# Hybrid HGRN2, pooling and expert kernel: scores among the gate projection, biases by row groups, down bias once

### Which function is being tuned?

```python
x = x + jnp.concatenate([o_rec, o_pool], axis=-1) @ w_out[l]
h = rmsnorm(x, norm2_g[l])
...
top_logit, top_e = lax.top_k(logits, TOP_K)
gate = jax.nn.softmax(top_logit, axis=-1)
...
def expert_block(args):
    xb, e = args
    gt = jnp.minimum(xb @ w_g[e] + b_g[e], SWIGLU_LIMIT)
    up = jnp.clip(xb @ w_u[e] + b_u[e], -SWIGLU_LIMIT, SWIGLU_LIMIT)
    act = (up + 1.0) * (gt * jax.nn.sigmoid(SWIGLU_ALPHA * gt))
    return act @ w_d[e] + b_d[e]
...
ys = ys * row_gate.astype(ys.dtype)[:, None]
out = jax.ops.segment_sum(ys, row_tok, num_segments=N + 1)[:N]
...
return rmsnorm(x, norm_f_g)
```

### What was edited?

Four of the nine score groups of the recurrence, which stood ahead of the gate projection, go between its matmuls. The one-hot matrix now has four groups of 32 rows, one for each half of the gate bias and of the up bias, and the four matmuls of a pair go to four row groups and four banks, in the down product of the pair before. The down bias leaves the pairs: gates times down biases is added to x once, ahead of the first pair, with four transposes, a copy on ScalarE, four matmuls and four additions on VectorE. The gather for the next pair stands behind the up product and not between its third and fourth quarter. The last norm's gain is put in two row groups, into banks 6 and 7.

```diff
-            for m, name in enumerate(("b_gate", "b_up", "b_down")):
-                dma(bias[m * E:(m + 1) * E, :], A[name][0], "bias_in")
+            for q in range(4):
+                r = slice(q % NH * HALF, (q % NH + 1) * HALF)
+                dma(bias[q * E:(q + 1) * E, 0:HALF], A[("b_gate", "b_up")[q // NH]][0, :, r], "bias_in")
+                dma(bias[q * E:(q + 1) * E, HALF:D], A["b_down"][0, :, r], "down_bias_in")
...
                     for c in range(KC):
                         if c == KC - 1 and t == T - 1:
                             ins.then_inc(ring_read, 1)
+                        if (t, c) in between:
+                            score(between[t, c])
                         ins = mm(bank[t][:], hT[:, c, t * P:(t + 1) * P], w[:, c, :], c == 0, c == KC - 1)
...
-            for n in range(5, 9):
-                score(n)
             pe.wait_ge(sem("v_ready"), 2)
-            tokens_first(4, "g_done")
+            tokens_first(4, "g_done", {(0, 1): 5, (0, 3): 6, (0, 5): 7, (0, 7): 8})
...
+            def bias_rows(i):
+
+                for q in range(2 * NH):
+                    rows = slice(q * E, (q + 1) * E)
+                    mm(bank[q][:], which[rows, i, :], bias[rows, 0:HALF], True, False)
...
-            bias_rows(0, 0, 0, (0,))
+            keep_clock(4, 6, ones)
             pe.wait_ge(sem("mixed"), 4)
             turn(x, 1, 1, 4, "hT2_done")
-            bias_rows(0, 0, 0, (1,))
+            keep_clock(4, 6, ones)
...
-            keep_clock(2, 6, ones)
+            pe.wait_ge(sem("which_ready"), 1)
+            pe.wait_ge(sem("bias_in"), 64)
+            bias_rows(0)
...
             gather()
+
+            def down_biases():
+
+                pe.wait_ge(sem("gate_ready"), 1)
+                for q in range(T * NH):
+                    ins = mm(bank[4][q * E:(q + 1) * E, 0:P], table[:, T + q // NH, 0:E], ident, True, True)
+                ins.then_inc(sem("gatesT_done"), 1)
+                pe.wait_ge(sem("down_bias_in"), 64)
+                pe.wait_ge(sem("xs_ready"), 2)
+                pe.wait_ge(sem("count_read"), 1)
+                pe.wait_ge(sem("gatesT_ready"), 1)
+                for q in range(T * NH):
+                    rows = slice(q * E, (q + 1) * E)
+                    ins = mm(bank[4 + q][:], gatesT[rows, :], bias[rows, HALF:D], True, True)
+                ins.then_inc(sem("down_bias_done"), 1)
+
+            down_biases()
...
-                pe.wait_ge(sem("up_read"), AHEAD + p * 2)
-                bias_rows(i, 1, 2)
-                product(n, i, 1, 2, xsT[i], lambda h: None, {2: gates_turned, 3: next_rows})
-                bias_rows(i, 2, 4)
+                product(n, i, 1, 2, xsT[i], lambda h: None, {2: gates_turned})
+                next_rows()
...
-                def next_gate_bias():
+                def next_biases():
                     pe.wait_ge(sem("actT_ready"), p * 2 + 2)
-                    bias_rows(1 - i, 0, 0)
-
-                product(n, i, 2, 4, actT, lambda h: pe.wait_ge(sem("actT_ready"), p * 2 + h + 1), {2: next_gate_bias})
+                    bias_rows(1 - i)
+
+                product(n, i, 2, 4, actT, lambda h: pe.wait_ge(sem("actT_ready"), p * 2 + h + 1), {2: next_biases})
...
-            pe.wait_ge(sem("normf_in"), 16)
+            pe.wait_ge(sem("normf_in"), 32)
+            pe.wait_ge(sem("added"), ADDED + PAIRS * 4 - T)
             for nh in range(NH):
-                mm(bank[2 + nh][:], ones[3 * E:3 * E + 1, :], bias[3 * E:3 * E + 1, nh * HALF:(nh + 1) * HALF],
+                mm(bank[6 + nh][:], ones[nh * E:nh * E + 1, :], bias[nh * E:nh * E + 1, HALF:D],
                    True, True).then_inc(sem("normf_wide"), 1)
...
+            dve.wait_ge(sem("down_bias_done"), 1)
+            for t in range(T):
+                for nh in range(NH):
+                    r = slice(nh * HALF, (nh + 1) * HALF)
+                    dve.tensor_tensor(x[:, t, r], bank[4 + NH * t + nh][:], x[:, t, r], ALU.add).then_inc(sem("added"), 1)
```

More of the change, by code:

```diff
@@ L38 @@
 AHEAD = 1
+ADDED = AHEAD + 4
 LIMIT = 7.0
@@ L58, in layer_constants @@
     w = max(WINDOWS)
-    parts["thrice"] = (t[:, None] % E == np.arange(E)[None, :]) * 1.0
+    parts["each"] = (t[:, None] % E == np.arange(E)[None, :]) * 1.0
     parts["short"] = np.tile(np.concatenate([n / np.minimum(np.arange(1, w + 1), n) for n in WINDOWS]), (P, 1))
@@ L93, in hybrid_hgrn2_pool_moe @@
         work = sb("work", [P, 13056])
-        which_rows = sb("which", [3 * E, 2, P])
+        which_rows = sb("which", [4 * E, 2, P])
         at = [0]
@@ L127, in hybrid_hgrn2_pool_moe @@
         gtT = view(T * P)
+        gatesT = gtT[:, 0:P]
         pick = view(T * P).rearrange("p (t s) -> p t s", t=T)
@@ L166, in const @@
             return consts[:, a:a + n]
-        ident, before, ones, thrice = const("ident"), const("before"), const("ones"), const("thrice")
+        ident, before, ones, each = const("ident"), const("before"), const("ones"), const("each")
         slot_no, expert_no = const("slot"), const("expert")
@@ L422, in _ @@
                                scale=hnorm[:, 0:1]).then_inc(sem("heads_ready"), 1)
-            for m, name in enumerate(("b_gate", "b_up", "b_down")):
-                dma(bias[m * E:(m + 1) * E, :], A[name][0], "bias_in")
-            dma(bias[3 * E:3 * E + 1, :], A["norm_f_g"].rearrange("(o d) -> o d", o=1), "normf_in")
+            for q in range(4):
+                r = slice(q % NH * HALF, (q % NH + 1) * HALF)
+                dma(bias[q * E:(q + 1) * E, 0:HALF], A[("b_gate", "b_up")[q // NH]][0, :, r], "bias_in")
+                dma(bias[q * E:(q + 1) * E, HALF:D], A["b_down"][0, :, r], "down_bias_in")
             for k in (0, 1, 3):
@@ L447, in _ @@
             load_aside(act, 4)
+            act.wait_ge(sem("gatesT_done"), 1)
+            act.copy(gatesT, bank[4][:, 0:P]).then_inc(sem("gatesT_ready"), 1)
             act.wait_ge(sem("gate_ready"), 1)
@@ L465, in pair_steps @@
                 act.copy(yy[:, 0:HALF], bank[4][:]).then_inc(sem("y0_ready"), 1)
+            act.wait_ge(sem("down_bias_done"), 1)
+            for nh in range(NH):
+                dma(bias[nh * E:nh * E + 1, HALF:D],
+                    A["norm_f_g"].rearrange("(o h d) -> o h d", o=1, h=NH)[:, nh, :], "normf_in")
             over = overflowed(act)
@@ L475, in _ @@
                             pair_steps(c * BODIES + n, i, n * 2 + i)
-                act.wait_ge(sem("added"), AHEAD + PASSES * PAIRS * 4)
+                act.wait_ge(sem("added"), ADDED + PASSES * PAIRS * 4)
             for q in range(T * NH):
-                act.wait_ge(sem("added"), AHEAD + PAIRS * 4 - T * NH + q + 1)
+                act.wait_ge(sem("added"), ADDED + PAIRS * 4 - T * NH + q + 1)
                 t, r = q % T, slice(q // T * HALF, (q // T + 1) * HALF)
@@ L532, in columns_first, with tokens_first @@
                         ins.then_inc(ring_read if m == HEADS - 1 else sem(name), 1)
-            def tokens_first(s, name):
+            def tokens_first(s, name, between={}):
                 w = front_block(s)
@@ L637, in _ @@
             w_out_rows(1, 0, 6).then_inc(sem("proj_done"), 1)
[L639 to L643, removed]
             def route(t):
@@ L658, in turn_logits @@
                 pe.wait_ge(sem("parts_ready"), t + 1)
[L659 to L665, removed]
+                mm(bank[2 + t][:, P:P + E], parts[:, t, :], each, True, True).then_inc(sem("logits_done"), 1)
+            def bias_rows(i):
+                for q in range(2 * NH):
+                    rows = slice(q * E, (q + 1) * E)
+                    mm(bank[q][:], which[rows, i, :], bias[rows, 0:HALF], True, False)
             for q in range(3):
@@ L672, in _ @@
             w_out_rows(1, 1, 6, lambda: turn_logits(0)).then_inc(ring_read, 1)
-            pe.wait_ge(sem("which_ready"), 1)
-            pe.wait_ge(sem("bias_in"), 48)
-            bias_rows(0, 0, 0, (0,))
+            keep_clock(4, 6, ones)
             pe.wait_ge(sem("mixed"), 4)
             turn(x, 1, 1, 4, "hT2_done")
-            bias_rows(0, 0, 0, (1,))
+            keep_clock(4, 6, ones)
             route(1)
@@ L729, in product @@
                                      ring[:, slot_of(i, j + e), c % ROWS, nh * HALF:(nh + 1) * HALF],
-                                     False, c == KC - 1)
+                                     m == 2 and c == 0, c == KC - 1)
                             if c % ROWS == ROWS - 1 and nh == NH - 1:
@@ L748, in next_rows @@
                     pe.wait_ge(sem("pick_ready"), p + 2)
-                    pe.wait_ge(sem("added"), AHEAD + p * 4)
+                    pe.wait_ge(sem("added"), ADDED + p * 4)
                     gather()
-                pe.wait_ge(sem("up_read"), AHEAD + p * 2)
-                bias_rows(i, 1, 2)
-                product(n, i, 1, 2, xsT[i], lambda h: None, {2: gates_turned, 3: next_rows})
-                bias_rows(i, 2, 4)
+                product(n, i, 1, 2, xsT[i], lambda h: None, {2: gates_turned})
```

(26 more changed lines are left out.)

### What does the profiler show before the change?

The page is one execution under the profiler, slowest core; times in us unless marked ns, Lnnn a source line. Parts: engine busy times, 40 slices in busy tenths (PEclk is TensorE's granted clock), DMA queues, the critical chain, the costliest instruction groups (busy, mean ns, idle before and its releaser), DMA issues.

```text
span 1079.0 us, 12886 instructions
## 1 busy us (share of the span) xinstructions
PE 1044.4 (97%) x5024; PEld 443.2 (41%) x5024; DVE 252.7 (23%) x500; ACT 102.1 (9%) x159; POOL 16.5 (2%) x25
## 2 busy tenths in 40 slices
PE   8979999999999999999999999999999999999997
PEld 7665444343434343433334343434343333434342
DVE  2463332221212122121221222212122121122122
ACT  2331210000100010001000000001000100010001
POOL 1000001000000000000000000000000000000000
PEclk9989999999999999999999999999999999999999
DMA  9971788999999999999999999999999999999993
GB/s 317 398 290 78 270 329 336 389 406 422 422 422 418 422 422 421 421 421 422 422 422 420 422 421 422 419 421 422 422 422 419 422 422 421 420 422 421 422 422 150
DMA packets 71430, 420.94 MB, mean 390 GB/s; under 512 B 10769, under 2 KB 13457, under 8 KB 24946
## 3 DMA queue, kind: packets, MB, share of 16 engines
q1 hardware_dynamic: 65040, 414.21, 93.4%
q10 hardware_dynamic: 6370, 6.46, 2.0%
HBM read 419.60 MB, written 1.05 MB: 390 GB/s over the span
## 4 chain that ended last, share of the span: by engine, by line
PE 78%; DMA 18%; issue 1%; SPq 1%; ACT 1%; DVE 0%; DVEq 0%; POOL 0%
PE bank L486 76%; DMA ring<-in_w_up 18%; SPq L278 1%; PE bank L760 1%; ACT work L463 1%; DMA x<-in_x 0%; PE bank L744 0%; PE bank L496 0%; DVEq L75 0%; DVE work L821 0%; ACT work L360 0%; POOL rstd L336 0%; PE bank L626 0%; DVE hn L816 0%; DVE x L1121 0%
## 5 line engine op out<-in xcount | busy, mean ns | idle before, releaser
L486 PE MATMUL bank<-ring,work 128*64 128x512 f32 (+1 forms) x3200 | 740.6, 596 | 18.8 <-DMA ring<-in_w_up 10.8
L486 PEld LDWEIGHTS bank<-ring,work 128*64 128x64 f32 (+1 forms) x3200 | 246.3, 139 | 469.0 <-issue 466.8
L486 PE MATMUL bank<-work,which 32*128 32x512 f32 x196 | 97.2, 614 | 0.0
L486 PE MATMUL bank<-work 128*32 128x32 f32 (+3 forms) x616 | 74.7, 303 | 7.5 <-issue 5.8
L1094 DVE COPY work<-bank 128x512 f32<-128x512 f32 x16 | 11.1, 691 | 260.5 <-PE bank L486 260.5
L1068 DVE TENSOR_SCALAR work<-bank 128x512 f32<-128x512 f32 x32 | 22.1, 692 | 196.7 <-PE bank L486 196.7
L486 PEld LDWEIGHTS bank<-work,hn 128*128 128x128 f32 x544 | 62.0, 192 | 13.3 <-issue 13.0
L486 PE MATMUL bank<-work,hn 128*128 128x128 f32 x544 | 65.3, 278 | 0.1
L486 PEld LDWEIGHTS bank<-work,which 32*128 32x128 f32 x196 | 32.4, 184 | 63.3 <-issue 63.2
L486 PEld LDWEIGHTS bank<-work 128*32 128x32 f32 (+2 forms) x616 | 37.8, 147 | 45.0 <-issue 42.9
L1083 DVE TENSOR_SCALAR work<-bank 128x512 f32<-128x512 f32 x32 | 22.1, 692 | 136.9 <-PE bank L486 136.9
(11 more groups left out here) (129 smaller groups left out, 233.1 us busy)
## 6 DMA issues: line engine op xcount, KB each, us to landing
ring<-in_w_gate SPq DMA_DIRECT2D x127, 1024.0 KB, 22.3
ring<-in_w_up SPq DMA_DIRECT2D x127, 1024.0 KB, 25.4
ring<-in_w_down SPq DMA_DIRECT2D x109, 1024.0 KB, 26.0
ring<-in_w_down SPq DMA_DIRECT2D x32, 512.0 KB, 22.5
ring<-in_w_in SPq DMA_DIRECT2D x4, 2048.0 KB, 21.9
ring<-in_w_out SPq DMA_DIRECT2D x2, 2048.0 KB, 21.8
work<-in_w_down ACTq DMA_DIRECT2D x6, 512.0 KB, 6.3
ring<-in_w_in SPq DMA_DIRECT2D x2, 1024.0 KB, 9.9
```

The costliest lines, as they stand in the source:

```text
L486: return pe.matmul(o, l, r, start=first, stop=last)
```

### How fast was the old version?

| what | value |
|---|---|
| median of 3 runs | 1081.46 us (1078.3 to 1082.9) |
| the profiled execution | 1080.8 us |
| its span in the profile | 1079.0 us |
| TensorE (PE) busy | 1044.4 us, 97% |
| VectorE (DVE) busy | 252.7 us, 23% |
| ScalarE (ACT) busy | 102.1 us, 9% |
| moved by DMA | 420.94 MB, mean 390 GB/s over the span |

### What was predicted before the run?

Weight transfers, full at 422 to 423 GB/s from about 222 us, were taken to set the pace; terms of -6.5, +2.5, -5, -1.5 and up to -0.5 sum to about -11 us, 10 taken: 1071 us, range 1065 to 1077.

### What happened to the run time?

The kernel now needs 0.84% less time.

The kernel after takes 1071.8 us (median of 4 runs, 1069.99 to 1072.43), against 1080.84 us before (4 runs, 1078.3 to 1082.9): a ratio of 0.9916 with a 95% interval of 0.9897 to 0.9934, a gain of 9.0 us. The profiled execution took 1071.61 us, with a span of 1069.8 us.

A forecast was written before the change was run, and what follows sets the result against it.

The forecast's parts named there:

- The front: Between scores and gate projection: 5.75 us without work and the projection's 15.42 us against 13.8, both mostly gone, -6.5 us.
- The down bias added once ahead of the pairs: Ahead of the first product: added transposes, a copy, a wait for the gathered rows and four matmuls, +2.5 us.
- One bias group for a pair in place of three: In each pair: three groups of 1.98 us become one of about 1 us, 4.8 us saved for each pair.
- four row groups work at once: Bias group in each pair: takes about 1 us if so; if not, the gain is only some 3 us smaller.
- How much of it counts: Pairs: the saving counts only while the transfer share is below full, a little over one pair, -5 us.
- The end: Behind the last up weights: two bias groups less, with the fourth quarter waiting for its landing, -1.5 us.
- the last norm: At the end: the last norm's matmuls in two row groups give up to -0.5 us.
- The rival, that longer gaps would take the clock down: Starved pairs: idle over 7 us lowers the clock, 2.5 us more in 16 pairs, near 1111 us; slower by over 0.5%: 0.05.

### Why was the prediction right, and where its terms were off?

The prediction was 1071 us, by about 10 us of gain; 1071.8 us and 9.0 were measured. The main cause stands: transfers of weights run at 422 GB/s from about 222 us to the last pair, so only what brought them forward before that, and what shortened the work behind the last landing, reached the end. In the trace the weights of the last pair land 7.7 us earlier and the work behind them is 1.5 us shorter. The runs isolate it: 65 us of TensorE work added in pairs 2 to 13 cost 0.6 us (2 us at most, if the kernel after always starts as slowly as in its profiled execution), while 11 us added in pairs 0 and 1 cost 4.8 us.

- **The front, forecast -6.5 us by spreading the scores:** the stretch of scores and gate projection became 6.2 us shorter. With the scores put back alone the kernel took 1077.37 us, with them spread alone in the kernel before 1075.28 us: 5.0 to 5.6 us of the gain are theirs, the largest part. As far as the end is concerned the term was 0.9 to 1.5 us too large. The prediction placed the 5.75 us without work between the scores and the projection; they stand within the scores, 98 instructions of which follow. It gave no reason for the gap, so that spreading would close it was a guess that held; the last section tells what the traces show of it.
- **The down bias added once ahead of the pairs, forecast +2.5 us:** the gather of the first rows started 4.84 us earlier than before and the first product 2.87 us earlier, so it cost 1.97 us.
- **One bias group for a pair in place of three, forecast -4.8 us for a pair:** three groups of 1.98 us less one of about 1 make 4.9, so the sum was 0.1 us off. That four row groups work at once was an assumption, and it held. Four matmuls of 32 rows (8 recorded instructions) occupy TensorE's timeline for 1.07 us (1049.36 to 1050.43), where two took 1.91. Pair 0 shrank by 5.11 us, from 57.03 to 51.92 (first row to first row of pair 1): 4.66 of it are the bias groups, three times 1.91 less 1.07. The Trainium skill, "TensorE: Matmul & The Clock Gate", in "Part 3: Packing small matmuls — row/col tiling", gives 3.07 times for four tiles of 32 rows and 512 columns. The trace agrees in kind and shows more: four one after the other would be 3.82 us, 3.6 times as long.
- **How much of it counts, forecast one pair and a little:** pair 0, no more. At the start of pair 1 the kernel after was 7.98 us ahead, at the last landing 7.67; pair 1, shorter again, added nothing. For the landing -9.0 us were forecast. The terms themselves came to -6.2 + 2.0 - 5.1 = -9.3 us; in the profiled execution 1.3 us of it went to a front that began with a lower clock, and 0.3 us to the saturated transfers. Two of the seven profiled executions have such a front, and three kernels that hold most of the change don't, so it counts as chance and not as a cost of the change.
- **The end, forecast -1.5 us for the last pair and up to -0.5 for the last norm:** 1.50 us and nothing. Behind the landing of the third quarter two bias groups of 1.91 us gave way to one of 1.07, and the fourth quarter now waits 1.3 us for its landing (the row of 1033.72). The norm's matmuls took 1.47 and not 1.98 us, but VectorE scaled its first half 7.10 us after the combining matmuls began, 7.02 before: it needs only the first half of them, and the two halves now end together. In this execution the granted clock also fell during these matmuls, to 0.58 on average from 1063.5 to 1064.6 us. With the gather put back alone, and with the scores put back alone, it was 1.00 there and they took 1.13 us, and VectorE began 6.79 and 7.17 us after the combining matmuls; so what this term is worth, if anything, lies within the spread of the end.
- **The rival, that longer gaps would take the clock down:** it didn't come true. With 13.0 us of gaps in 114 us, none of the waits for weights over 1.4 us, the granted clock stayed at 1.00.
- **What the prediction left out:** the moved gather. With the bias group between the up product and the transposes gone, VectorE's reading of the up banks would have stood bare; the gather covers it. Put back to its old place alone it costs 2.0 us by the medians (1073.8 us) and 1.5 us by the profiled executions; pair 0 alone is 1.85 us longer, so it would have shrunk by 3.3 us and not by 5.1. The forecast of the pair was right only because the gather was moved with the rest, for which the prediction gave no reason: that much of its closeness is luck.

### What carries over to other kernels?

Where a saturated stream of transfers sets the end, find the moment from which it is saturated and sum what it moved less than its full rate before that: this is what can be won, besides work behind the last landing, and savings in between are worth next to nothing. Runs of very small matmuls are best spread between large ones. When a piece of work is taken from in front of a wait, put something else there, as the piece may have covered another engine.

### What did the runs show of the hardware that was not expected?

**TensorE stopped at a count of instructions.** The gap of 5.75 us stood in the middle of a run of small matmuls without any wait. Before, TensorE does 222 of the recorded matmuls of the last five score groups and then stops. In the kernel after it does 64 + 2 + 64 + 4 + 64 + 4 + 20 = 222 of scores and projection together and stops there too, for 0.21 us; so it does with the scores put back (222), with the scores spread in the kernel before, and with TensorE work added in pairs 0 and 1 or in pairs 2 to 13. The order of the matmuls differs and the count doesn't, so the stop belongs to the place in the stream of instructions and not to a result that is missing. In the queue of instruction loads a packet of 0.02 MB moves between 75.0 and 75.5 us before, while the weights move at about 435 GB/s (72 to 75.5 us), and TensorE goes on at 77.64. With the scores put back it moves between 74.0 and 74.5 and TensorE goes on at 76.53; with the scores spread in the kernel before, 75.0 to 75.5 and 77.69; in the kernel after, 76.0 to 76.5 and 78.61; with the gather put back, 76.5 to 77.0 and 78.77. So work resumes 1.8 to 2.7 us behind that packet each time, and what the spreading changed is that large matmuls fill the time until then. That TensorE waited for the instructions of this packet is inferred from the count and the packet; no record names the wait. The Trainium skill, "Runtime: NRT & Kernel Launch", in "Instruction fetch mechanics", says that an engine's instructions are refilled in 16 KiB blocks by its own transfer queue, and that the cost is mostly hidden. The traces agree with the size (13 packets of 0.21 MB in all before); the cost was not hidden here, 4.6 to 5.8 us where the small matmuls stand together. That the refill was late because of the weights on the same engines is argued, and no run isolates it.

**The clock behind the gap.** Before, the granted clock was 0.50 (the 1.2 GHz level) from 76.5 to 82 us, behind the gap, and 1.00 (2.4 GHz) from 82 us on. The projection took 15.42 us, where the same 32 instructions are an estimated 14 at 1.00, by the 18 that take 7.99 us in the kernel after. In the kernel after it is 1.00 throughout this stretch.

**The clock at the start varies.** In the profiled executions of the kernel after and of that with the gather put back, the second group of 12 transposes at the start took 2.82 and 2.52 us, in the other five 1.53; the granted clock from 10 to 14 us was 0.70 in the kernel after and 1.00 in that before. The front of the profiled execution after lost 1.3 us by it (its first score group of the last five starts at 71.06 and not 69.72). TensorE had worked 1.79 us and then idled 1.61 us ahead of the first transposes, against 2.47 and 0.87 before. What decided it no run isolates.
